# Attention over a paged cache: half of each sequence's value pages issued by ScalarE, half of the key pages double-buffered

**Profiler page.** The page is one execution under the profiler, slowest core; times in us unless marked ns, Lnnn a source line. Parts: engine busy times, 40 slices in busy tenths (PEclk is TensorE's granted clock), DMA queues, the critical chain, the costliest instruction groups (busy, mean ns, idle before and its releaser), DMA issues. The chain is left out here.

```text
span 3160.6 us, 50476 instructions
## 1 busy us (share of the span) xinstructions
PE 2922.4 (92%) x19638; PEld 2684.3 (85%) x19638; DVE 1487.0 (47%) x2312; ACT 1076.4 (34%) x2005; POOL 91.7 (3%) x127
## 2 busy tenths in 40 slices
PE   6999977897989999999998999787899999999996
PEld 4899963555979999999996999776789999999995
DVE  4244034665475444544458103364565444444546
ACT  4111112445453333233335213343554323333232
POOL 0000000000000000000000000350000000000000
PEclk9999988987989999999998999898999999999998
DMA  6333175882231111111113302343431111111113
GB/s 236 125 129 129 43 294 198 305 294 86 81 126 55 40 53 40 46 42 51 46 44 132 135 21 95 125 157 117 162 116 48 46 53 46 40 53 40 46 43 119
DMA packets 145663, 320.64 MB, mean 101 GB/s; under 512 B 13633, under 2 KB 78882, under 8 KB 137218
## 3 DMA queue, kind: packets, MB, share of 16 engines
q1 hardware_dynamic: 104786, 249.85, 22.6%
q10 hardware_dynamic: 40752, 69.09, 6.1%
HBM read 273.25 MB, written 45.64 MB: 101 GB/s over the span
## 5 line engine op out<-in xcount | busy, mean ns | idle before, releaser
L251 PE MATMUL f_acc<-h_hi,f_hi 128*128 128x352 f32 x1536 | 501.2, 326 | 6.5 <-DVE h_lo L1711 4.3
L251 PE MATMUL f_acc<-h_lo,f_hi 128*128 128x352 f32 x1536 | 495.5, 323 | 0.0
L251 PE MATMUL f_acc<-h_hi,f_lo 128*128 128x352 f32 x1536 | 494.8, 322 | 0.0
L251 PE MATMUL f_acc<-m_hi,f_hi 128*128 128x352 f32 x1224 | 398.9, 326 | 9.0 <-DVE m_lo L1711 4.3
L251 PE MATMUL f_acc<-m_lo,f_hi 128*128 128x352 f32 x1224 | 394.6, 322 | 0.0
L251 PE MATMUL f_acc<-m_hi,f_lo 128*128 128x352 f32 x1224 | 394.3, 322 | 0.0
L251 PE MATMUL f_acc<-f_ghi,f_hi 128*128 128x352 f32 x1056 | 344.4, 326 | 7.0 <-DVE y L1812 7.0
L251 PE MATMUL f_acc<-f_glo,f_hi 128*128 128x352 f32 x1056 | 339.8, 322 | 0.0
L251 PE MATMUL f_acc<-f_ghi,f_lo 128*128 128x352 f32 x1056 | 339.5, 321 | 0.0
L1805 DVE TENSOR_TENSOR y<-y,f_acc 128x1056 f32<-128x1056 f32 x160 | 200.3, 1252 | 260.3 <-PE f_acc L251 260.3
L1613 DVE TENSOR_TENSOR f_lo<-f_st,f_hi 128x1024 fp32r<-128x1024 f32 x174 | 210.6, 1220 | 212.8 <-ACT f_hi L1257 212.7
(11 more groups left out here) (405 smaller groups left out, 5108.2 us busy)
## 6 DMA issues: line engine op xcount, KB each, us to landing
f_st<-w_ffn SPq DMA_DIRECT2D x132, 512.0 KB, 3.4
kt<-cache_k SPq DMA_DIRECT2D x128, 256.0 KB, 5.0
vt<-cache_v SPq DMA_DIRECT2D x64, 256.0 KB, 6.0
att_vt<-cache_v SPq DMA_DIRECT2D x64, 256.0 KB, 6.8
gla_ada_w<-w_ada SPq DMA_DIRECT2D x14, 1024.0 KB, 7.4
x<-y ACTq DMA_DIRECT2D x9, 1408.0 KB, 6.3
ret_ada_w<-w_ada ACTq DMA_DIRECT2D x12, 1024.0 KB, 7.6
y<-w_qkv SPq DMA_DIRECT2D x10, 1024.0 KB, 6.1
```

The costliest lines, as they stand in the source:

```text
L251: last = nc.tensor.matmul(out, a(kk), b(kk), start=(n == 0), stop=(n == 3 * nk - 1))
```

**Starting point.**

| what | value |
|---|---|
| time, median of 3 runs | 3163.57 us (3155.43 to 3168.57) |
| the profiled execution's own time | 3162.47 us |
| its span | 3160.6 us |
| granted TensorE clock, mean share | 0.954 |
| TensorE / VectorE / ScalarE busy | 92% / 47% / 34% |
| `kt<-cache_k`, 128 issues of 256 KB, median to landing | 5.0 us |
| `vt<-cache_v`, 64 issues of 256 KB, median to landing | 6.0 us |

**Task.**

```python
def _diff_attend(q, k, v, q_pos, k_pos, lam):
    s = jnp.einsum('bqhmd,bkhmd->bhmqk', q, k).astype(jnp.float32) * (DH_B ** -0.5)
    mask = k_pos[None, :] <= q_pos[:, None]
    p = jax.nn.softmax(jnp.where(mask, s, -jnp.inf), axis=-1)
    a = p[:, :, 0] - lam * p[:, :, 1]
    return jnp.einsum('bhqk,bkhe->bqhe', a.astype(v.dtype), v)
...
k_past = cache_k[e][page_table].reshape(DEC_BATCH, PAST_LEN, H_B, 2, DH_B)
v_past = cache_v[e][page_table].reshape(DEC_BATCH, PAST_LEN, H_B, DV_B)
```

**Patch.** Two tiles' worth of `qkT`, the retention's queries and keys, which attention doesn't read, become a second place for the first two key groups, used by odd sequences. SyncE issues these two groups after the scores of the sequence before last, the other two after the scores of the last one as before, and only value groups 0 and 1. Value groups 2 and 3 of every sequence, the first one too, are issued by ScalarE, which reads their page numbers itself: group 2 ahead of the exponential of the cached scores, group 3 behind it.

```diff
+        kt_other = [qkT[:, b:b + 2, :].rearrange("p b t -> p (b t)")[:, 0:GP * H * PAGE].rearrange(
+            "p (j h t) -> p j h t", j=GP, h=H) for b in (QA, KA)]
+        HALF = len(kt_other)
         k_in = [k.sem(f"k_in{n}") for n in range(G)]
+        k_other_in = [k.sem(f"k_other_in{n}") for n in range(HALF)]
...
+            def load_keys(page, n, odd):
+                dst, sem = (kt_other[n], k_other_in[n]) if odd and n < HALF else (kt[n], k_in[n])
+                load(n, cache_k, page, "o p h k -> p o h k", dst, sem)
+
+            def sequence(q, odd):
+                page = load_pages(sp, ids, q, cache_k)
+                sp.wait_ge(c_scored, q)
+                for n in range(HALF):
+                    load_keys(page, n, odd)
+                sp.wait_ge(c_scored, q + 1)
+                for n in range(HALF, G):
+                    load_keys(page, n, odd)
+                new_values(q)
+                values(page, 0)
...
             def values(page, first):
-                for n in range(first, G):
+                for n in range(first, AHEAD):
                     load(n, cache_v, page, "o p f -> p o f", vt[n], cv_in[n])
...
             new_values(0)
-            values({j: sp.value_load(ids[0:1, bass.ds(j, 1)], min_val=0, max_val=cache_v.shape[0] - 1)
-                    for j in range(AHEAD * GP, NPG)}, AHEAD)
-            with sp.Fori(1, NB) as q:
-                page = load_pages(sp, ids, q, cache_k)
-                sp.wait_ge(c_scored, q + 1)
-                for n in range(G):
-                    load(n, cache_k, page, "o p h k -> p o h k", kt[n], k_in[n])
-                new_values(q)
-                values(page, 0)
+            sequence(1, True)
+            with sp.Fori(1, NB // 2) as j:
+                sequence(j * 2, False)
+                sequence(j * 2 + 1, True)
...
-                for n in range(G):
+                odd = r % 2 == 1
+                for n in range(HALF):
+                    pe.wait_ge((k_other_in if odd else k_in)[n], i * (SEQS // 2 * 16 * GP) + (r // 2 + 1) * (16 * GP))
+                for n in range(HALF, G):
                     pe.wait_ge(k_in[n], i * (SEQS * 16 * GP) + (r + 1) * (16 * GP))
+                keys = [*(kt_other if odd else kt[0:HALF]), *kt[HALF:G]]
...
-                                                kt[n][:, :, h, :], start=(h == 0), stop=(h == H - 1))
+                                                keys[n][:, :, h, :], start=(h == 0), stop=(h == H - 1))
...
+            def values_behind(i, r, n):
+
+                q = i * SEQS + r
+                act.wait_ge(c_summed, q + 1)
+                for j in range(GP):
+                    page = act.value_load(ids[0:1, bass.ds(q * NPG + (n * GP + j), 1)], min_val=0,
+                                          max_val=cache_v.shape[0] - 1)
+                    load_page(act, cache_v, page, "o p f -> p o f", vt[n], j).then_inc(cv_in[n], 16)
...
                     if s < STEPS and s % WIN == 0:
+                        values_behind(i, s // WIN, AHEAD)
                         cached_exps(i, s // WIN)
+                        values_behind(i, s // WIN, AHEAD + 1)
```

**After the run.** Run time went up by 0.81%.

The changed kernel takes 3184.73 us (median of 4 runs, 3183.52 to 3185.33) against 3162.9 us of the kernel before: 1.0081 times as long, 95% interval 1.006 to 1.0102. It is slower, by 21.8 us between the medians (their quotient is 1.0069, inside the interval).

What follows compares the result with a forecast made beforehand. TensorE was taken to set the pace. Four short sequences at 6 to 8 us and four long at 2 to 3 lose about 36 us, 9 are gained, a few absorbed: about +24, so 3187 us, range 3162 to 3208.

Steps and rivals of the forecast that it cites:

- What a page costs its issuer: ScalarE's issuing in attention: 0.66 us per page number plus 0.50 per issue, about 4.6 us per four pages, twice per sequence.
- What stands behind it: ScalarE's exponentials in attention, which TensorE follows: 5.8 us late per short sequence, 2 to 3 us per long one.
- The rival forecast: Issues hide in ScalarE's 40.5 us idle before cached exponentials; only the 9.1 us gain shows: 3154 us; faster 0.06, within 0.5% 0.28.
- The gain on the keys: Second sequence's keys in attention go out about 9 us earlier, so TensorE's 9.1 us wait for them vanishes.
- Late values: Short sequences' value products: the last page lands about 6 us after its issue near 640 us, delaying products 6 to 8 us.
- the few that were to be absorbed: TensorE's other short idle times in attention should absorb a few us of the loss.

**Why the prediction was right.**

Forecast were 3187 us and slower; measured were 3184.73 us, 1.0081 times the kernel before (1.006 to 1.0102). The main cause is ScalarE's time: it reads eight page numbers and issues eight transfers per sequence in the middle of its exponentials, and TensorE waits for those. When ScalarE only did this work, into a tile that nobody reads, and all real transfers stayed as they were, the kernel took 3184.27 us against 3155.47 us of the kernel before on that chip, 28.8 us longer by the medians and 24.9 by the means; the change's ScalarE part with the real values took 3184.53 us there. The other part, half of the keys in a second place, took 3158.36 us alone, 1.0005 times (0.999 to 1.0019): nothing. So the mechanism and the direction were right; that the sum came within 3 us is in part luck, as the terms show.

- **What a page costs its issuer.** Taken from SyncE's queue: 0.66 us for a page number and 0.50 for an issue, 1.16 us a page, on the assumption that ScalarE is no faster. Right: four pages took ScalarE 3.7 to 4.1 us from the start of the first issue to the end of the last, 1.1 to 1.25 us from one to the next. The Trainium skill, page "DMA: Bandwidth & Descriptors", section "Issuing engines are not separate DMA queues", says that starting DMAs from several engines saves only the time of initiating them, usually small beside the transfer. The first half agrees: SyncE's time was what the change saved, its first key going out 10.0 us after the stage's first issue instead of 20.2. On the second half, a page cost 1.1 to 1.25 us with its page number beside a median of 4.0 us from issue to landing, which is smaller; but a group of four held ScalarE for about as long as one page takes to land, and what that costs depends on what stands behind it.
- **What stands behind it.** In every short sequence the lateness was put at 5.8 us, 2.3 ahead of the cached exponential and 3.5 behind it, from the rows of one of them. In that one, at about 635 us, ScalarE's idle time before the two exponentials rose from 2.27 to 4.21 and from 1.11 to 3.78 us, by 4.6 us together. The part behind held everywhere: ScalarE idled 3.7 to 4.1 us there in all eight sequences. The part ahead did not: in the other seven sequences ScalarE had waited 2.9 us or more for VectorE there before (4.75, 3.94 and 4.12 us in the other short ones), and still waits for VectorE after, so the sequence that was read was the tightest of all. In long sequences the forecast was 2 to 3 us each: TensorE's wait for the exponential that follows rose there from about 1.2 to 3.7–4.2 us in all four, by 2.7 on average. The Trainium skill, page "TensorE: Matmul & The Clock Gate", in the paragraph on engine queue depths, calls ScalarE a strict FIFO; the trace agrees in that order is kept: the prompt's exponential whose maximum was ready at 649.24 us started at 651.95, behind the fourth issue, which ended at 651.69. The paragraph doesn't speak of issues; that they hold up the exponentials is what the trace shows.
- **Idle time as a hiding place.** The rival forecast was that the issues hide in the 40.5 us in which ScalarE waited before the cached exponentials. Half of it held: with only the group behind the exponential the loss was 23.3 us of 28.8, so the group ahead, which uses that time, added just 5.5, no more than the runs differ. But the group behind has hardly any idle time to hide in: 1.11 us in the sequence that was read.
- **The gain on the keys.** The 9.1 us wait for the second sequence's keys was said to vanish, and it did. It wasn't the early start of half of the keys that did it: with ScalarE issuing its values but all keys in one place it was gone too. Two things worked on it at once. SyncE no longer issued the first values ahead of the keys, so that these went out 11.6 us after the stage's first issue in that run, 20.2 before; and TensorE came to them later, since ScalarE had held up the first sequence (33.4 us with the change, 24.8 before). With ScalarE only doing the work of issuing, and SyncE's queue as before, the wait had shrunk to 3.6 us already, and that kernel took no longer (3184.27 us) than the one with the real values, in which it was gone (3184.53) and TensorE waited 5.8 us for late values instead. The sum counted the gain and ScalarE's lateness as if they were independent; they overlap, and no run shows a gain of 9 us in the time.
- **Late values.** Said: products 6 to 8 us late in each short sequence. The short ones did lose 3.5 to 12.1 us, 30.3 together or 7.6 each, but the agreement is luck: only 4.3 us of it was waiting for values, in two places; the pages landed after a median of 4.0 us, not 6, and the late exponentials had already pushed the products back.
- **What the sum left out.** Two terms. TensorE's matmuls of the stage took 7.8 us more, at a granted clock of 0.82 instead of 0.87; in the sequence at 635 us the clock was 0.64 instead of 0.84, and a row of products that took 0.62 us before took 1.07 us behind the new waits. And ScalarE's loop turned about 4 us later (below), for which TensorE waited 3.7 us.

In TensorE's time the stage adds up so: waits for ScalarE from 12.0 to 41.2 us (the loop's turn included), 4.3 for late values, 9.1 less for keys, about 3 less in other waits (the few that were to be absorbed), 7.8 more in matmuls, together +29.0, where the forecast was +24. The whole program grew by 21.8, since the rest came out shorter; had it not, the forecast would have been some 5 us too low.

**What to carry to other kernels.**

An engine that is busy only 34% of the time isn't free to issue transfers: what counts is which of its instructions stand behind the issues and who waits for those. Find the issuing cost per transfer in the queue of the engine that issues now, register reads included, and compare it with the idle time at that place, not with the idle time of the engine. The second buffer bought nothing here, because the queue that fills it had other work ahead of it, and later on nobody waited for the first. And a wait that goes away is a gain only if nothing else holds the same engine at that place: here ScalarE's lateness would have covered more than half of it anyway.

**What the runs showed of the hardware.**

ScalarE's loop has two passes. Where its body held the issues, the second pass began late. ScalarE's rows across the turn, before and after (a row of `ACTq` is the issue of a transfer):

```profile
625.95 0.28 ACT L2544 ACTIVATE y<-att_ps_o 128x128 f32 x1 [2.29 <-PE att_ps_o L2323]
626.50 1.02 ACTq L2568 DMA_DIRECT2D att_v<-values  x2
```

```profile
634.76 0.28 ACT L2562 ACTIVATE y<-att_ps_o 128x128 f32 x1 [2.29 <-PE att_ps_o L2337]
639.56 1.09 ACTq L2595 DMA_DIRECT2D att_v<-values  x2
```

The next pass's first issue came 0.3 us after the last copy of the pass before in the kernel before and with the keys alone, 4.5 us after it with the change, and 2.6 to 2.8 us in the three other kernels with ScalarE's issues. The profile's instruction queue q14 moved 42 packets before, 44 with the keys alone, 52 with the change and 47 to 49 in the others, so the fetching of a longer loop body may be the reason; that wasn't tested. The sequence after the turn lost most, 12.1 us; some 4 of them are the late turn: TensorE waited 3.68 us for the first exponential behind it, and not at all before the change.

ScalarE's sequencer begins on the next issues while the engine still computes: the first page number behind the cached exponential was read from 647.3 us, during it, and the first of those issues started at 647.99 us, while the last instruction of the exponential ran from 647.97 to 648.17.
